# Beginning of a trunk kernel on one core: three token tiles counted singly, the first gate piece and the first query piece moved ahead of transposes

## The chip, the cores and the metric

The kernel runs on one core of a Trainium2 chip. A core has a matrix engine (TensorE, here PE), a vector engine (VectorE, DVE), an activation engine (ScalarE, ACT), a general engine (GpSimd, POOL) and a queue that issues transfers (SyncE, SP). Each engine runs its own instruction stream in order and waits for the others by semaphores. The metric is device time in microseconds; smaller is better. Before the change the median of three runs is 2776.46 us (2774.82 to 2777.8).

## The reference

One inference step of a two-layer trunk over 1152 tokens (1024 prompt frames, and 8 streams of 16 frames) of width 1024. Layer 0 mixes tokens with an mLSTM, layer 1 with a chunked MLP; each is followed by a SwiGLU feed-forward block. Only the very beginning matters here: the normalisation ahead of the mLSTM, its gates and its queries.

```python
def rmsnorm(x, g):
    xf = x.astype(jnp.float32)
    y = xf * lax.rsqrt(jnp.mean(xf * xf, axis=-1, keepdims=True) + EPS)
    return (y * g.astype(jnp.float32)).astype(x.dtype)

def mlstm_mixer(xn, state, w_in, b_gate, g_out, w_out):
    p = (xn @ w_in).astype(jnp.float32)
    q, k, v, o, gi, gf = jnp.split(...)          # widths 512, 512, 1024, 1024, 4, 4
    gates = soft_cap(jnp.concatenate([gi, gf], axis=-1) + b_gate)
    ...

def trunk(x, ...):
    for i in range(DEPTH):
        xn = rmsnorm(x, g_mix[i])
        y, (C, n, m) = mlstm_mixer(xn, ...)      # i = 0
        x = x + y
        x = x + swiglu(rmsnorm(x, g_ffn[i]), f_w_gu[i], f_w_down[i])
    return rmsnorm(x, g_final), ...
```

## The kernel before, in words

The 1152 tokens are nine tiles of 128 (numbered 0 to 8, the last one holds the running streams), in three groups of three tiles (TPG = 3, NG = 3). All products run in float32 precision as three passes: a weight or an activation is split into a rounded part (hi) and a remainder (lo), and hi x hi, lo x hi and hi x lo are summed. So PE needs, of a group, the transposed input xT, its rounded part xn_hi and its remainder xn_lo.

The beginning goes through these steps (line numbers of the kernel before):

- SP (L569) loads tiles 0, 1, 2, then the rows of gains (L576), the gate weights and the first query weights (L563), then tiles 3 to 8. Each tile counts on the semaphore of its group, x_loaded[g], and PE waits for all three tiles of a group.
- PE first turns a unit matrix 28 times with nothing to compute (L979), then transposes tile by tile (L999): 8 matmuls a tile, 4 for the lower half of the width and 4 for the upper one. The lower half is copied out of PSUM by DVE (`turned`, L2114), the upper one by ACT (L1602).
- PE transposes the gain rows (L984) after group 0, and DVE copies them (L2128); gains_ready says so.
- Of each group, ACT writes xn_hi in 8 pieces (L1611), and DVE follows piece by piece with xn_lo (`lower`, L2101). Between these pieces DVE does the copies of the next group, after the pieces that TURN_WITH names.
- `gate_piece(g)` (L960): for each of 8 pieces k, PE waits for xn_lo of group g and piece k, then runs 3 matmuls. `first_query(g)` (L923, through unit_piece) is 24 matmuls with the first query weights.
- PE's order before: turns of tiles 0-2, gains, turns of tiles 3-5, gate_piece(0), turns of tiles 6-8, first_query(0), gate_piece(1), first_query(1), gate_piece(2), the row sums (L1014), first_query(2).
- The row sums need the squares of every token: `row_squares(c)` (L1594) on ACT for the nine tiles, then a root (L1616), a reciprocal (L2137) and a diagonal matrix dmat (L2139) on DVE. Before, ACT does tiles 0 and 1 ahead of everything and the other seven after xn_hi of the last group.
- POOL splits weights. The gate weights take two short operations (L829, L833), a full unit takes one for hi (L820) and one for lo (L824), each 128 x 1024. The first query unit is split as soon as it has landed. The second unit waits for the last xn_lo of group 2.

At the end of the program a row of final gains is loaded, and in each of the four heads the state matrices (c_loaded) and the state vector (n_loaded) are loaded; each had a semaphore of its own.

## Time and profile before

| | before |
|---|---|
| median of 3 runs | 2776.46 us |
| lowest and highest run | 2774.82 and 2777.8 us |
| span of the profiled execution | 2775.2 us |
| its own time | the span, 2775.2 us; no other is given for it |
| busy: PE, DVE, ACT, POOL | 2748.4, 1516.6, 737.4, 1118.5 us |

The span runs from the first to the last instruction of one profiled execution. PE is busy 99% of it. "Clock" in the rows below is the share of TensorE's full speed that was granted: 1.00 is 2.4 GHz and 0.50 is 1.2 GHz. Busy time of PE includes matmuls at the half clock.

### The profile page before, as it was taken

To read this page: it belongs to the slowest core of one execution; us is meant where nothing else is said; L and a number is where in the kernel's file an instruction comes from. 1 tells how busy PE (TensorE), PEld (TensorE's weight loads), DVE (VectorE), ACT (ScalarE), POOL (GpSimd) and SP (SyncE) were. 2 spreads that over 40 slices of the span, in tenths; PEclk is the share of its full clock that TensorE was granted. 3 is DMA by queue.
4 is the path that set the end of the run, shared out by engine and by line. 5 is a ranking of instruction groups with operands and counts; after the bars stand their busy time and mean duration, and the time that the engine had idled before them with its cause. 6 is when DMAs were issued, how large, how long until landed. Compare 5 with 4: busy or idle time off the path is not lost.

```text
span 2775.2 us, 48475 instructions
## 1 busy us (share of the span) xinstructions
PE 2748.4 (99%) x18522; PEld 2705.9 (98%) x18522; DVE 1516.6 (55%) x2886; ACT 737.4 (27%) x1482; POOL 1118.5 (40%) x731
## 2 busy tenths in 40 slices
PE   9999999999999999999999999999999999999999
PEld 7898989899999999999999999999999999999999
DVE  4555362886555555556511465600575555555557
ACT  5302020452222222223411311300532222222224
POOL 4232223135444444444334143344244444444441
PEclk9999999999999999999999999999999999999999
DMA  3321212111111111111111121111111111111112
GB/s 108 90 71 41 71 48 70 41 39 46 45 46 45 45 45 45 45 45 53 31 47 39 54 59 35 37 53 38 46 31 46 45 45 45 45 45 45 45 46 88
DMA packets 188209, 139.39 MB, mean 50 GB/s; under 512 B 6899, under 2 KB 176715, under 8 KB 188108
## 3 DMA queue, kind: packets, MB, share of 16 engines
q1 hardware_dynamic: 188108, 137.96, 16.9%
q8 instruction: 73, 1.20, 0.2%
q14 instruction: 28, 0.23, 0.0%
HBM read 127.32 MB, written 10.62 MB: 50 GB/s over the span
## 4 chain that ended last, share of the span: by engine, by line
PE 90%; DVE 6%; ACT 2%; issue 1%; POOL 0%; SPq 0%; DMA 0%; DVEq 0%; ACTq 0%; POOLq 0%
PE ps L1274 33%; PE ps L923 23%; PE ps L1331 18%; PE ps L1406 7%; PE ps L1096 4%; PE ps L1468 1%; DVE xs_lo L2464 1%; DVE p_lo L2707 1%; PE ps L1514 1%; DVE xn_lo L2101 1%; PE ps L1216 1%; DVE state L2301 0%; PE ps L960 0%; ACT xs_hi L1721 0%; DVE xT L2447 0%
## 5 line engine op out<-in xcount | busy, mean ns | idle before, releaser
L1274 PE MATMUL ps<-xs_hi,w_lo 128*128 128x288 f32 x2496 | 740.0, 296 | 0.0
L1274 PE MATMUL ps<-xs_hi,w_hi 128*128 128x288 f32 x2496 | 738.9, 296 | 0.5 <-issue 0.5
L1274 PE MATMUL ps<-xs_lo,w_hi 128*128 128x288 f32 x2496 | 727.8, 292 | 0.0
L846 POOL TENSOR_TENSOR w_lo<-w_raw,w_hi 128x512 fp32r<-128x512 f32 x304 | 403.8, 1330 | 572.0 <-ACT w_hi L1709 572.0
L820 POOL TENSOR_TENSOR w_hi<-w_raw,ones 128x1024 fp32r<-128x1024 f32 x80 | 197.4, 2468 | 764.0 <-PE ps L923 525.6
L1274 PEld LDWEIGHTS ps<-xs_lo,w_hi 128*128 128x128 f32 x2496 | 475.8, 191 | 0.3
L1274 PEld LDWEIGHTS ps<-xs_hi,w_hi 128*128 128x128 f32 x2496 | 469.0, 188 | 1.4 <-issue 1.1
L1274 PEld LDWEIGHTS ps<-xs_hi,w_lo 128*128 128x128 f32 x2496 | 467.7, 187 | 0.0
L1709 ACT ACTIVATE w_hi<-w_raw 128x512 fp32r<-128x512 f32 x304 | 190.5, 630 | 778.8 <-POOL w_raw L872 244.3
L2447 DVE TENSOR_TENSOR xT<-xT,ps 128x384 f32<-128x384 f32 x528 | 285.8, 552 | 192.6 <-PE ps L1331 186.6
L1331 PE MATMUL ps<-hg_hi,w_hi 128*128 128x384 f32 x1008 | 339.0, 336 | 3.5 <-DVE hg_lo L2439 3.5
L1331 PE MATMUL ps<-hg_hi,w_lo 128*128 128x384 f32 x1008 | 338.7, 336 | 0.0
L1331 PE MATMUL ps<-hg_lo,w_hi 128*128 128x384 f32 x1008 | 338.7, 336 | 0.0
L923 PE MATMUL ps<-xn_hi,w_hi 128*128 128x384 f32 x768 | 259.9, 338 | 0.0
L923 PE MATMUL ps<-xn_hi,w_lo 128*128 128x384 f32 x768 | 258.1, 336 | 0.0
L923 PE MATMUL ps<-xn_lo,w_hi 128*128 128x384 f32 x768 | 258.1, 336 | 0.0
L824 POOL TENSOR_TENSOR w_lo<-w_raw,w_hi 128x1024 fp32r<-128x1024 f32 x80 | 197.2, 2465 | 6.3
L846 POOL TENSOR_TENSOR w_lo<-left_sum,w_hi 128x512 fp32r<-128x512 f32 x80 | 105.1, 1313 | 231.1 <-ACT w_hi L1709 231.1
L1331 PEld LDWEIGHTS ps<-hg_hi,w_hi 128*128 128x128 f32 x1008 | 189.5, 188 | 3.9 <-DVE hg_lo L2439 3.9
L1331 PEld LDWEIGHTS ps<-hg_lo,w_hi 128*128 128x128 f32 x1008 | 189.6, 188 | 0.0
L1331 PEld LDWEIGHTS ps<-hg_hi,w_lo 128*128 128x128 f32 x1008 | 189.5, 188 | 0.0
L1406 PE MATMUL ps<-w_hi,xn_hi 128*128 128x256 f32 x576 | 162.0, 281 | 0.7 <-DVE xT L2447 0.7
(332 smaller groups left out, 4953.6 us busy)
## 6 DMA issues: line engine op xcount, KB each, us to landing
w_raw<-in_f_w_gu_dram SPq DMA_DIRECT2D x88, 512.0 KB, 3.8
w_raw<-in_f_w_down_dram SPq DMA_DIRECT2D x44, 512.0 KB, 3.5
w_raw<-in_b_w_in_dram SPq DMA_DIRECT2D x32, 512.0 KB, 3.9
w_raw<-in_a_w_in_dram SPq DMA_DIRECT2D x24, 512.0 KB, 4.5
w_raw<-in_b_w_out_dram SPq DMA_DIRECT2D x16, 512.0 KB, 3.8
out_dram<-y_out SPq DMA_DIRECT2D x9, 512.0 KB
x_in<-in_x_prompt_dram SPq DMA_DIRECT2D x8, 512.0 KB, 6.2
c_nat<-in_state_C_dram SPq DMA_DIRECT2D x8, 512.0 KB, 8.5
```

The source lines that it names most:

```text
L820: nc.gpsimd.tensor_tensor(w_hi[s][:, :, :], w_raw[r][:, :, :], ones[:, :].unsqueeze(1).to_broadcast([P, KD, P]), ALU.mult)\
L824: nc.gpsimd.tensor_tensor(w_lo[s][:, :, :], w_raw[r][:, :, :], w_hi[s][:, :, :].bitcast(F32), ALU.subtract).then_inc(split, 1)
L846: nc.gpsimd.tensor_tensor(left(layer, w_lo, pos), src, left(layer, w_hi, pos).bitcast(F32), ALU.subtract).then_inc(left_lo, 1)
L923: ins = pe.matmul(out, w[slot][:, k, :], x(k), start=(first and n == 0), stop=(last_one and n == total - 1))
L1096: ins = pe.matmul(bank(b, DV), x[:, kk, c * P:(c + 1) * P], wide(w[W_HEADS.slots[u]])[:, k, :], start=(kk == 0 and m == 0), stop=(kk == KD ...
L1216: ins = pe.matmul(bank(t, DV + 1), q_blk[:, b, :], c_smp[:, b, :], start=False, stop=(b == DEC_B - 1))
L1274: ins = pe.matmul(out, left(layer, w, pos)[:, k, :], r[:, s, x, k, :], start=(first and k == 0 and m == 0), stop=(last_one and k == KH - 1 ...
L1331: ins = pe.matmul(bank(m), left(layer, w, pos + a)[:, j % KH, :], tok(r[:, a, :], g), start=(a == 0 and t == 0), stop=(a == 1 and t == 2))
L1406: ins = pe.matmul(bank(V_BANK[c], VW), x[:, kk, c * P:(c + 1) * P], wide(w[W_BV.slots[u]])[:, k, :], start=(kk == 0 and m == 0), stop=(kk ...
L1468: ins = pe.matmul(ps[6 + t % 2][:, k * P:(k + 1) * P], vs[:, c, f, :], mix[:, c // NP, q, :], start=True, stop=True)
L1709: act.activation(left(layer, w_hi, pos), src, ACT.Copy).then_inc(left_hi, 1)
L2447: dve.tensor_tensor(tok(xT[:, j, :], g), tok(xT[:, j, :], g), bank(b), ALU.add)\
```

## The change

- The loads of tiles 0, 1 and 2 get a semaphore each (X_PARTS); tiles 3-5 and 6-8 stay counted in threes. PE waits for the part of the tile it turns, ahead of each tile.
- On PE, gate_piece(0) moves ahead of the turns of tiles 3-5 (with the wait for gains_ready, the gate weights' split and its bank), and first_query(0) moves ahead of the turns of tiles 6-8.
- On DVE, the copies of tiles 3-5 no longer stand between the xn_lo pieces of group 0 but behind all eight. Those of tiles 6-8 stay between the pieces of group 1.
- On ACT, no squares stand ahead of the first copies; the squares of tiles 0, 1 and 2 come after xn_hi of group 0, the other six at the end.
- Two semaphores go: n_loaded is counted on c_loaded, and the final gains' row on rows_loaded.

```diff
+X_PARTS = [(0,), (1,), (2,), (3, 4, 5), (6, 7, 8)]
+def x_part(c):
+    return next(n for n, part in enumerate(X_PARTS) if c in part)
...
-TURN_WITH = [(2, 3, 4), (3, 4, 6)]
+TURN_WITH = [(), (3, 4, 6)]
...
-                    sp.dma_start(x_in[:, c, :], src).then_inc(x_loaded[g], 16)
+                    sp.dma_start(x_in[:, c, :], src).then_inc(x_loaded[x_part(c)], 16)
...
-                sp.dma_start(n_nat[:, :], n_in[bass.ds(h, 1)].rearrange("o b d -> (o b) d")).then_inc(n_loaded, 16)
+                sp.dma_start(n_nat[:, :], n_in[bass.ds(h, 1)].rearrange("o b d -> (o b) d")).then_inc(c_loaded, 16)
...
             for c in range(NT):
                 if c == TPG:
                     pe.wait_ge(rows_loaded, 16 * 5)
                     pe.transpose(ps[6][:, 0:G_ALL], gain_rows[:, :], ident[0:G_ALL, 0:G_ALL])\
                         .then_inc(gains_turned, 1)
-                if c == 2 * TPG:
+                    pe.wait_ge(gains_ready, 1)
                     pe.wait_ge(split, 1)
                     turned_in(GATE_BANKS[0], 2 * c)
                     gate_piece(0)
-                if c % TPG == 0:
-                    pe.wait_ge(x_loaded[c // TPG], 16 * TPG)
-                if c == TPG:
-                    pe.wait_ge(gains_ready, 1)
+                if c == 2 * TPG:
+                    first_query(0)
+                pe.wait_ge(x_loaded[x_part(c)], 16 * len(X_PARTS[x_part(c)]))
                 for half in range(2):
...
-            first_query(0)
             turned_in(GATE_BANKS[1])
             gate_piece(1)
...
-                pe.wait_ge(c_loaded, h * 32 + 32)
-                pe.wait_ge(n_loaded, h * 16 + 16)
+                pe.wait_ge(c_loaded, h * 48 + 48)
...
             for g in range(NG):
-                if g == 0:
-                    row_squares(0)
-                    row_squares(1)
                 for c in range(g * TPG, (g + 1) * TPG):
...
+                if g == 0:
+                    for c in range(TPG):
+                        row_squares(c)
-            for c in range(2, NT):
+            for c in range(TPG, NT):
                 row_squares(c)
...
                     if g < NG - 1 and k in TURN_WITH[g]:
                         turned(TPG * (g + 1) + TURN_WITH[g].index(k))
+                if g == 0:
+                    for c in range(TPG, 2 * TPG):
+                        turned(c)
```

PE around the turns of tiles 3-5, before: L999 are turns, L984 the gains, L960 the gate piece. The eight pieces k repeat the three L960 rows, each with its wait for n_lo.

```order
L999 MATMUL ps<-ident,x_in 128x128 [waits x_loaded0]
L999 MATMUL ps<-ident,x_in 128x128 x23
L984 MATMUL ps<-ident,gain_rows 128x64 [waits rows_loaded]
L999 MATMUL ps<-ident,x_in 128x128 [waits gains_ready,x_loaded1]
L999 MATMUL ps<-ident,x_in 128x128 x7
L960 MATMUL ps<-xn_hi,w_hi 8x384 [waits n_lo,xt_act,units_split]
L960 MATMUL ps<-xn_hi,w_hi 8x384 [waits n_lo]
L999 MATMUL ps<-ident,x_in 128x128 [waits xt_dve,x_loaded2]
```

The same place after the change (L1003 are turns, L989 the gains, L965 the gate piece, L928 the query piece):

```order
L1003 MATMUL ps<-ident,x_in 128x128 [waits x_loaded0]
L1003 MATMUL ps<-ident,x_in 128x128 [waits x_loaded1]
L1003 MATMUL ps<-ident,x_in 128x128 [waits x_loaded2]
L989 MATMUL ps<-ident,gain_rows 128x64 [waits rows_loaded]
L965 MATMUL ps<-xn_hi,w_hi 8x384 [waits xt_act,n_lo,units_split,gains_ready]
L965 MATMUL ps<-xn_hi,w_hi 8x384 [waits n_lo]
L1003 MATMUL ps<-ident,x_in 128x128 [waits x_loaded3]
L928 MATMUL ps<-xn_hi,w_hi 128x384 [waits xt_dve,units_split]
L1003 MATMUL ps<-ident,x_in 128x128 [waits xt_dve,x_loaded4]
```

The gate piece, with its waits for n_lo, now stands between the gains and the turns of tiles 3-5, and the query piece ahead of the turns of tiles 6-8.

DVE from the first copies to the xn_lo pieces of group 1, before (L2114 copies, L2101 xn_lo pieces):

```order
L2114 COPY xT<-ps 128x4x128 [waits xt_pe] x3
L2128 COPY gains<-ps 128x64 [waits gains_turned]
L2101 SCALAR_TENSOR_TENSOR xn_lo<-xT,gains,xn_hi 128x384 [waits n_hi,xt_dve,gains_ready]
L2101 SCALAR_TENSOR_TENSOR xn_lo<-xT,gains,xn_hi 128x384 [waits n_hi] x2
L2114 COPY xT<-ps 128x4x128 [waits xt_pe]
L2101 SCALAR_TENSOR_TENSOR xn_lo<-xT,gains,xn_hi 128x384 [waits n_hi]
L2101 SCALAR_TENSOR_TENSOR xn_lo<-xT,gains,xn_hi 128x384 [waits n_hi] x3
L2101 SCALAR_TENSOR_TENSOR xn_lo<-xT,gains,xn_hi 128x384 [waits n_hi,xt_dve]
```

And after (L2116 copies, L2103 pieces):

```order
L2116 COPY xT<-ps 128x4x128 [waits xt_pe] x3
L2130 COPY gains<-ps 128x64 [waits gains_turned]
L2103 SCALAR_TENSOR_TENSOR xn_lo<-xT,gains,xn_hi 128x384 [waits n_hi,xt_dve,gains_ready]
L2103 SCALAR_TENSOR_TENSOR xn_lo<-xT,gains,xn_hi 128x384 [waits n_hi] x7
L2116 COPY xT<-ps 128x4x128 [waits xt_pe] x3
L2103 SCALAR_TENSOR_TENSOR xn_lo<-xT,gains,xn_hi 128x384 [waits n_hi,xt_dve]
```

The eight pieces of group 0 now stand together, and the three copies of the next group behind them.

## Rows read from the trace of the kernel before

**Rows 1.** The page's part 4: shares of the chain of waits.
```profile
PE 90%; DVE 6%; ACT 2%; issue 1%; POOL 0%; SPq 0%; DMA 0%; DVEq 0%; ACTq 0%; POOLq 0%
```

**Rows 2.** The chain of waits, 0 to 110 us: start us, length us, what.
```profile
8.01 6.30 DMA x_in<-in_x_prompt_dram
...
14.36 4.51 PE ps L999 x24
18.87 4.17 PE ps L960 x24
23.04 2.62 PE ps L999 x24
25.66 4.18 PE ps L923 x24
...
42.35 1.96 PE ps L1014 x10
```

**Rows 3.** SP's timeline; then landings of tiles 0, 1, 2 (KB, us from issue).
```profile
0.82 1.35 SPq L569 DMA_DIRECT2D x_in<-in_x_prompt_dram  x3
...
x_in<-in_x_prompt_dram SPq DMA_DIRECT2D x1, 512.0 KB, 3.6
...
x_in<-in_x_prompt_dram SPq DMA_DIRECT2D x1, 512.0 KB, 4.7
...
x_in<-in_x_prompt_dram SPq DMA_DIRECT2D x1, 512.0 KB, 6.1
```

**Rows 4.** Timeline of PE: start us, us, engine, line [idle before <-releaser].
```profile
1.68 4.73 PE L979 MATMUL ps<-ident 128*128 128x128 f32 x28 [1.68 <-POOLq L770]
7.88 2.84 PE L999 MATMUL ps<-ident,x_in 128*128 128x128 f32 x24 [1.46 <-DMA x_in<-in_x_prompt_dram]
10.64 0.28 PE L984 MATMUL ps<-ident,gain_rows 64*128 64x64 f32 x1
```

**Rows 5.** Timeline of ACT.
```profile
9.95 1.55 ACT L1602 ACTIVATE xT<-ps 128x512 f32<-128x512 f32 x3
11.61 4.16 ACT L1611 ACTIVATE xn_hi<-xT,gains 128x384 fp32r<-128x384 f32 x8
...
27.02 4.17 ACT L1611 ACTIVATE xn_hi<-xT,gains 128x384 fp32r<-128x384 f32 x8 [0.72 <-DVE xT L2114]
...
31.09 1.04 ACT L1594 ACTIVATE sig_o<-x_in 128x1024 f32<-128x1024 f32 x1
```

**Rows 6.** Timeline of DVE: xn_lo pieces of group 0, of group 2, and dmat.
```profile
12.38 0.87 DVE L2101 SCALAR_TENSOR_TENSOR xn_lo<-xT,gains,xn_hi 128x384 fp32r<-128x384 f32 x1 [1.20 <-ACT xn_hi L1611]
...
13.17 2.72 DVE L2101 SCALAR_TENSOR_TENSOR xn_lo<-xT,gains,xn_hi 128x384 fp32r<-128x384 f32 x1
...
27.74 4.32 DVE L2101 SCALAR_TENSOR_TENSOR xn_lo<-xT,gains,xn_hi 128x384 fp32r<-128x384 f32 x8 [0.23 <-ACT xn_hi L1611]
...
40.37 1.36 DVE L2139 TENSOR_TENSOR dmat<-ident,r_v 128x1152 f32<-128x1152 f32 x1
```

**Rows 7.** Timeline of POOL: the split of the first query unit.
```profile
10.48 2.35 POOL L820 TENSOR_TENSOR w_hi<-w_raw,ones 128x1024 fp32r<-128x1024 f32 x1 [0.68 <-DMA w_raw<-in_a_w_in_dram]
12.91 2.56 POOL L824 TENSOR_TENSOR w_lo<-w_raw,w_hi 128x1024 fp32r<-128x1024 f32 x1
```

**Rows 8.** Timeline of POOL and of DVE, 52 to 56 us.
```profile
52.41 2.37 POOL L824 TENSOR_TENSOR w_lo<-w_raw,w_hi 128x1024 fp32r<-128x1024 f32 x1
...
53.59 1.24 DVE L2170 TENSOR_SCALAR num<-num 128x36 f32<-128x36 f32 x1
```

**Rows 9.** Stretches: length; busy (instructions) of PE, PEld, DVE, ACT, POOL; clock, DMA, GB/s.
```profile
11.53:14.94 3.41, 0.58 (x5) 0.58 (x6) 2.56 (x2) 3.33 (x7) 3.33 (x2) 1.00 1.02 414
14.94:18.36 3.42, 3.42 (x18) 3.42 (x17) 3.42 (x6) 2.03 (x4) 0.53 (x1) 0.50 0.96 341
...
1349.50:1353.00 3.50, 2.15 (x18) 2.15 (x19) 2.21 (x4) 1.26 (x2) 0.00 (x0) 0.99 0.00 0
1353.00:1356.40 3.40, 3.40 (x18) 3.40 (x17) 0.63 (x1) 2.70 (x7) 0.00 (x0) 0.50 0.00 0
```

More of the change, by code:

```diff
@@ L444, in build @@
         ident_ok, const_ok = sem("ident_ok"), sem("const_ok")
-        x_loaded = [sem(f"x_loaded{g}") for g in range(NG)]
+        x_loaded = [sem(f"x_loaded{n}") for n in range(len(X_PARTS))]
         rows_loaded = sem("rows_loaded")
@@ L485, in build @@
         wd_mm, wd_add = sem("wd_mm"), sem("wd_add")
-        c_loaded, n_loaded, c_stored = sem("c_loaded"), sem("n_loaded"), sem("c_stored")
+        c_loaded, c_stored = sem("c_loaded"), sem("c_stored")
         stored = sem("stored")
@@ L511, in build @@
         yt_pe, yt_act, yt_dve = sem("yt_pe"), sem("yt_act"), sem("yt_dve")
-        final_row_loaded = sem("final_row_loaded")
         block = ctx.enter_context(nc.Block())
@@ L745, in _ @@
             sp.dma_start(final_row, g_final[0:D // 2].unsqueeze(0).to_broadcast([P, D // 2]))\
-                .then_inc(final_row_loaded, 16)
+                .then_inc(rows_loaded, 16)
             for c in range(NT):
@@ L1589, in row_squares @@
             def row_squares(c):
-                act.wait_ge(x_loaded[c // TPG], 16 * TPG)
+                act.wait_ge(x_loaded[x_part(c)], 16 * len(X_PARTS[x_part(c)]))
                 if c >= 2:
@@ L2074, in scaled @@
                 if c == 0:
-                    dve.wait_ge(final_row_loaded, 16)
+                    dve.wait_ge(rows_loaded, 16 * 6)
                 dve.wait_ge(yt_pe, 2 * c + 1)
```

## The prediction

> **What bounds the kernel now.** I read the page first, then the chain of waits, then the timelines of the first 45 us. The reader is to see in the page's part 4 that PE holds 90% of the chain [rows 1]: from 14.36 us on PE has work at every moment of the beginning, and whatever moves its first 45 us earlier or later moves the whole program by as much, since nothing later waits for anything but PE's own progress. In the chain [rows 2] the reader sees where the beginning stands: a load until 14.3, then 24 turns (4.51), the gate piece of group 0 (4.17), 24 turns again (2.62 for the same work), a query piece (4.18), three more stretches of that size, and the row sums from 42.35 on. Two things are close under that chain. The diagonals that the row sums need are done at 40.37 + 1.36 = 41.73 [rows 6], 0.6 us ahead of PE. And the first 24 turns of the chain are slow because the clock was at 0.50 from 14.94 to 18.36 [rows 9], after PE had done nothing from 10.92 (the end of the gains' turn at 10.64 + 0.28 [rows 4]) to 14.36.
>
> So the end of the beginning is the later of two things: PE's own work, and the chain "turns of tiles 6-8, copies, xn_hi of group 2, squares, root, diagonals" on ACT and DVE. The measure of the change is when the row sums (42.35 before) start, and at what clock.
>
> **The first turns.** Tiles 0, 1 and 2 are issued from 0.82 on, one each 0.45 us, and land after 3.6, 4.7 and 6.1 us [rows 3]: at 4.4, 6.0 and 7.8. The idle turns end at 1.68 + 4.73 = 6.4 and the turns began at 7.88 [rows 4]. Counted singly, tile 0 can start at 6.3; a tile is 8 of the 24 turns that took 2.62 [rows 2], so 0.87, and tile 2 ends at 8.9. The gains' turn comes at 9.1 instead of 10.64, if their rows have landed (the trace bounds that only by 10.64). ACT no longer does two squares ahead of its copies (2 x 1.05, from 1.04 for one [rows 5]); its third copy ends at about 9.65 instead of 11.50 (9.95 + 1.55), the gains are there at 9.6, and xn_hi of group 0 starts at 9.75 instead of 11.61: 1.86 us earlier.
>
> **The xn_lo pieces of group 0: where this gain stops.** The first followed xn_hi by 12.38 - 11.61 = 0.77, so it is now due at 10.52. But in the rows DVE's first piece took 0.87 and its second 2.72, against 4.32 / 8 = 0.54 undisturbed [rows 6]. The second ends at 15.89, and POOL's lo split, 12.91 to 15.47 [rows 7], covers it all but the last 0.42; the first ends at 13.25, 0.42 after POOL's hi split ended at 12.83. So a piece that meets a split waits until it is over, then needs 0.42. The same is seen elsewhere: an operation on 36 elements took 1.24, ending just after a split of 52.41 + 2.37 = 54.78 [rows 8]. POOL's splits are released by a load and do not move. So I reckon: piece 0 due at 10.52, behind POOL's 10.48, done at 13.25 as before; piece 1 at 15.89 as before; pieces 2 to 7 at 0.53 each, since the copies have left: 19.06. If DVE wins the 0.04 us, POOL's work is pushed back by about as much as DVE gains, or one piece is saved: 18.5 at the earliest. Without such waiting the pieces would be done at 10.52 + 4.32 = 14.84.
>
> The Trainium skill (SBUF — State Buffer, Who interferes with whom) says that a DVE instruction with two SBUF inputs and a GpSimd instruction that reads SBUF exclude each other for the whole instruction, and that issue order decides who waits. Two rows above agree with it (2.72 and 0.87); by the rule the 0.04 us between 10.48 and 10.52 is a coin toss, worth about half a microsecond here.
>
> **The gate piece ahead of tiles 3-5.** It needs 4.17 / 8 = 0.52 of PE for each piece k, and its wait for xn_lo now stands ahead of the turns of tiles 3-5, whose data is there at 14.31 (8.01 + 6.30 [rows 2]). PE stands still from 9.3 to 13.3, does piece 0, and stands again until 15.95. At full clock it ends with the last piece, 19.1 + 0.52 = 19.6. But PE does no more between 11.53 and 14.94 than the 0.58 us it did before [rows 9], and then the clock fell to 0.50 for the stretch to 18.36. At half clock pieces 1 and 2 take 1.04 each (to 18.0), piece 3 ends at 18.7, the other four at 20.8. I take 20.8; ends 19.1 (no fall, DVE first) and 22.5 (half clock for a second such stretch).
>
> **From there to the row sums.** Turns of tiles 3-5: 20.8 + 2.62 = 23.4. Query piece 0: to 27.6 (its weights are split at 15.47, its bank is copied out at 23). The gate piece and the turns of 3-5 are thus done at 23.4, which before was 23.04: their 1.9 of half clock has only moved from the turns to the gate piece. And since the query piece now stands ahead of them too, the turns of tiles 6-8 start at 27.6 instead of 23.04. Is DVE or ACT later than PE there? xn_hi of group 1 starts behind the copies of tile 5, at 20.8 + 3.5 = 24.3; four xn_lo pieces are done at 24.3 + 0.77 + 2.16 = 27.2, before tile 6 comes (28.1). So from 27.6 everything runs as it did from 23.04: xn_hi of group 2 came 27.02 - 23.04 = 3.98 later [rows 2, 5], now at 31.6. From 27.02 to the diagonals at 41.73 it was 14.71 with seven squares; with six it is 13.66, so 45.25. PE itself has 2.62 + 4.17 x 3 after 27.6 and is there at 42.7, and now waits 2.5 us. Row sums at 45.3 instead of 42.35: 3.0 us later. The bounds of the gate piece's end carry over: +1.3 (19.1) to +4.7 (22.5).
>
> **The clock after the new wait.** The rows show two falls: after the 3.44 us without work, and in the middle of the program, where PE waited 1.5 us and ran one-column matmuls until 1351.5 and the clock was 0.50 from 1353.0 to 1356.4 [rows 9]. A wait of 2.5 us lies between these. A fall costs what it cost the turns, 4.51 - 2.62 = 1.9, at most; by the count of matmuls in the second stretch, half of 3.4 = 1.7. Bounds 0 and 1.9; I take 1.7, since the smaller of the two waits had a fall behind it. Behind the row sums stand only PE-bound pieces (8.3 us and more), so nothing hides it.
>
> **Costed at nothing.** The merged semaphores: the final row's load is long over when it is asked for, and the state vector follows the matrices on one queue; one wait less in each head is a few hundredths. The four waits more on PE are of the same size. SP issues the same transfers in the same order. POOL's second unit waits for the last xn_lo of group 2, now at 36.6 instead of 32.1; it is split by 41.6, and PE needs it at 51. This cover of 9 us would have to go before it costs.
>
> **Sum.** +3.0 + 1.7 = +4.7 us. On the profiled execution's span of 2775.2 this is 2779.9; the median of the runs is 1.3 above that span, so 2776.5 + 4.7 = 2781.2, given as 2781. Its own range: +1.3 (no falls) to +6.6 (long stretch at half clock in the gate piece, then a fall), 2777.8 to 2783.1.
>
> **Rivals.**
> 1. *DVE does not wait for POOL, not slower.* If pieces of group 0 run at 0.54 from 10.52, the gate piece ends at 15.4 at full clock, the turns of 6-8 start at 15.4 + 2.62 + 4.18 = 22.2 instead of 23.04, and the diagonals are there 0.8 + 1.05 = 1.9 earlier, at 39.8, ACT's chain still being the later one. The row sums start at 39.9 instead of 42.35, 2.4 earlier: 2774.1. With a fall behind PE's wait (now 2.6 us) 0.7 are left: 2775.8. It decides as soon as the last xn_lo of group 0 is there before 17.3, when the row sums would start at 42.3. For it: xn_hi is 1.9 earlier and the turns of 3-5 run at full clock. Against it: the 2.72 us of one piece.
> 2. *The clock stays low, slower beyond what can be told.* PE is idle from 9.3 to 15.95 but for half a microsecond; if the half clock holds for two such stretches under the gate piece, its end is 22.5, and with the fall behind the row sums' wait this is +4.7 + 1.7 = +6.4: 2782.9. For it: PE is emptier before the gate piece than before the turns then. Against: in both rows the clock was back after 3.4 us of work.
> 3. *The change does what it says and no more:* the gate piece fills PE's wait for the loads, but at half clock, which takes 1.7 of rival 1's gain: 0.7 earlier, 2775.8, or 1.0 later with a fall behind the row sums' wait too, 2777.5. Both are counted with rival 1.
>
> **How the numbers follow.** The forecast 0.70, rivals 1 and 3 together 0.12, rival 2 0.15, anything else 0.03. A measurement of this kernel can tell 0.2%, 5.55 us: below 2770.9 is faster, above 2782.0 slower. Rivals 1 and 3 are within it, rival 2 beyond it; of the forecast a sixth lies above +5.55. So slower 0.15 + 0.12 = 0.27, faster 0.02 for what I have not seen, within 0.71. The range must leave out no more than 2 in 10: from 2775.5, which leaves out the best end of rival 1, to 2784, which leaves out what is beyond rival 2.
>
> **What would show it.** In the profile of the changed kernel: the gains' turn at 9.1; xn_hi of group 0 at 9.75; an xn_lo piece of over 2 us while POOL splits; the last of group 0 at 18.5 to 19.1; L1003's second group not before 19.1 though its data is there at 14.3; a gap of some 2.5 us of PE ahead of the row sums; a clock of 0.50 behind it. Wrong: the turns of tiles 3-5 starting before 17 would break the step on POOL; row sums starting without a gap would break the one on ACT's chain; a clock of 1.00 after the gap takes 1.7 off.

## The result, and the profile after

| | before | changed |
|---|---|---|
| median of 9 runs each, us | 2777.16 (2774.82 to 2779.97) | 2785.45 (2782.96 to 2787.17) |
| profiled execution: span, us | 2775.2 | 2783.7 |

The ratio is 1.0025 [1.0017, 1.0034]. The medians differ by 8.3 us (the ratio by itself would be 6.9), where 4.7 had been forecast, and 2785.45 lies 1.5 us outside the range. The range was added to a median of three runs of before, 2776.46; over nine runs it is 0.7 higher. Eleven later runs of the same changed kernel gave 1.0016 [1.0007, 1.0025], +4.9 us (below). The profiled execution of the first series took 2785.53 us, its span 2783.7; it is 8.5 us longer than before's.

The page of the changed kernel, parts 1 (PE's share) and 4 (shares of the chain, as [rows 1]):

```profile
PE 2752.1 (99%) x18522; PEld 2707.5 (97%) x18522; DVE 1519.5 (55%) x2886; ACT 737.5 (26%) x1482; POOL 1118.5 (40%) x731
...
PE 88%; DVE 7%; ACT 2%; issue 1%; POOL 0%; DVEq 0%; ACTq 0%; POOLq 0%
```

Its chain of waits in the first 50 us, against [rows 2] (start, length, what):

```profile
1.68 5.12 PE ps L984 x28
6.80 2.63 PE ps L1003 x24
...
10.93 5.40 DVE xn_lo L2103 x2
...
16.38 5.07 PE ps L965 x21
21.45 2.62 PE ps L1003 x24
24.07 4.18 PE ps L928 x24
...
44.54 1.37 DVE dmat L2144
...
46.04 3.79 PE ps L1017 x10
```

The reader sees the moved pieces in their new places (L965 the gate piece, ahead of the turns L1003; L928 the query piece, ahead of the last turns) and two things that [rows 2] do not have: two DVE pieces of together 5.40 us that hold the gate piece, and row sums that start at 46.04 instead of 42.35 and take 3.79 instead of 1.96. The timelines of DVE, POOL and PE say why the first two pieces are so long and how long PE waits for them (columns as in [rows 4]):

```profile
10.93 2.74 DVE L2103 SCALAR_TENSOR_TENSOR xn_lo<-xT,gains,xn_hi 128x384 fp32r<-128x384 f32 x1 [1.04 <-ACT xn_hi L1610]
13.60 2.72 DVE L2103 SCALAR_TENSOR_TENSOR xn_lo<-xT,gains,xn_hi 128x384 fp32r<-128x384 f32 x1
...
10.91 2.35 POOL L825 TENSOR_TENSOR w_hi<-w_raw,ones 128x1024 fp32r<-128x1024 f32 x1 [0.73 <-DMA w_raw<-in_a_w_in_dram]
13.34 2.56 POOL L829 TENSOR_TENSOR w_lo<-w_raw,w_hi 128x1024 fp32r<-128x1024 f32 x1
...
13.82 0.48 PE L965 MATMUL ps<-xn_hi,w_hi 128*8 128x384 f32 x1 [4.20 <-DVE xn_lo L2103]
16.38 0.49 PE L965 MATMUL ps<-xn_hi,w_hi 128*8 128x384 f32 x1 [1.44 <-DVE xn_lo L2103]
46.04 3.79 PE L1017 MATMUL ps<-dmat,ones 128*128 128x128 f32 x10 [2.66 <-DVE dmat L2144]
```

Each DVE piece ends 0.4 us after one of POOL's splits (10.91 + 2.35 = 13.26, 13.34 + 2.56 = 15.90), as the prediction had it; a piece undisturbed takes 0.54. The stretches of the clock, as [rows 9] (length; busy of PE, PEld, DVE, ACT, POOL; clock, DMA, GB/s):

```profile
12.33:19.16 6.83, 3.90 (x12) 1.43 (x13) 6.83 (x8) 5.11 (x10) 3.49 (x2) 0.50 0.98 360
46.47:49.88 3.41, 3.41 (x10) 2.20 (x9) 0.55 (x1) 0.95 (x4) 0.00 (x0) 0.50 0.00 0
616.50:619.90 3.40, 3.40 (x12) 3.40 (x13) 1.27 (x3) 3.24 (x4) 0.91 (x1) 0.50 0.65 190
```

The first is twice as long as the stretch before, 14.94 to 18.36. The second halves the row sums' clock and begins 0.4 us after PE's wait. The third lies at a place that the change does not touch and where the clock stood at 1.00 before.

**Where 8.5 us went.** The same matmul is looked up in both profiles, and its start compared. The second matmul behind the row sums (L928, before L923) starts at 49.92 against 44.32: +5.6, of which +3.85 is the later start of the row sums (42.19 is the first of their matmuls before) and +1.75 their clock. At the wait near 616 us (616.32 against 610.60) it is +5.7. The fall there costs 1.8: the first matmul of the next loop (L1276) starts at 643.61 against 636.09, +7.5. A loop that both kernels have (L1406 before, L1408 now) starts with the same +7.5 (1337.72 against 1330.19) and ends with +9.3 (1549.23 against 1539.95): 1.75 more in this execution; in no other profile, of either kernel, was the loop slower than before's by more than 0.1 us, its fall of the clock left out. At the end before had a fall that the changed kernel hadn't (the stretch below), which gives 1.65 back. That makes the 7.6 by which PE's last matmul ends later (2770.89, now 2778.50); the last 0.9 of the span lies behind it, in the last stores. Twelve of the fifteen profiles have no such fall at the end, so the profile of before is on this point not a usual one. Before, near its end:

```profile
2766.00:2769.40 3.40, 3.40 (x18) 3.40 (x19) 0.93 (x2) 1.49 (x3) 0.00 (x0) 0.51 0.59 240
```

### The profile page after: what moved, and what is told of

It reads as the page before. It is cut to its first block, busy times and chain, and to the rows that moved or that the text cites. A ratio compares the mean times of both kernels' runs of the same rounds, so it can differ in the third digit from the quotient of the medians.

```text
span 2783.7 us, 48475 instructions
## 1 busy us (share of the span) xinstructions
PE 2752.1 (99%) x18522; PEld 2707.5 (97%) x18522; DVE 1519.5 (55%) x2886; ACT 737.5 (26%) x1482; POOL 1118.5 (40%) x731
## 4 chain that ended last, share of the span: by engine, by line
PE 88%; DVE 7%; ACT 2%; issue 1%; POOL 0%; DVEq 0%; ACTq 0%; POOLq 0%
PE ps L1276 33%; PE ps L928 23%; PE ps L1333 17%; PE ps L1408 7%; PE ps L1099 4%; PE ps L1470 1%; DVE xs_lo L2469 1%; DVE xn_lo L2103 1%; DVE p_lo L2712 1%; PE ps L1516 1%; DVE xT L2452 1%; PE ps L1218 1%; DVE state L2306 0%; DVE xs_lo L2462 0%; ACT xs_hi L1723 0%
## 5 line engine op out<-in xcount | busy, mean ns | idle before, releaser
L1276 PE MATMUL ps<-xs_hi,w_lo 128*128 128x288 f32 x2496 | 740.0, 296 | 0.0
L1276 PE MATMUL ps<-xs_hi,w_hi 128*128 128x288 f32 x2496 | 738.9, 296 | 0.7 <-DVE xs_lo L2462 0.5
L1276 PE MATMUL ps<-xs_lo,w_hi 128*128 128x288 f32 x2496 | 727.8, 292 | 0.0
L1276 PEld LDWEIGHTS ps<-xs_lo,w_hi 128*128 128x128 f32 x2496 | 475.7, 191 | 0.3
L1276 PEld LDWEIGHTS ps<-xs_hi,w_hi 128*128 128x128 f32 x2496 | 468.9, 188 | 1.6 <-issue 1.4
L1276 PEld LDWEIGHTS ps<-xs_hi,w_lo 128*128 128x128 f32 x2496 | 467.7, 187 | 0.0
L928 PE MATMUL ps<-xn_hi,w_hi 128*128 128x384 f32 x768 | 260.1, 339 | 0.0
L928 PE MATMUL ps<-xn_hi,w_lo 128*128 128x384 f32 x768 | 258.1, 336 | 0.0
L928 PE MATMUL ps<-xn_lo,w_hi 128*128 128x384 f32 x768 | 258.1, 336 | 0.0
L1408 PE MATMUL ps<-w_hi,xn_hi 128*128 128x256 f32 x576 | 162.9, 283 | 0.8 <-DVE xT L2452 0.8
```

The costliest lines, as they stand in the source:

```text
L928: ins = pe.matmul(out, w[slot][:, k, :], x(k), start=(first and n == 0), stop=(last_one and n == total - 1))
L1276: ins = pe.matmul(out, left(layer, w, pos)[:, k, :], r[:, s, x, k, :], start=(first and k == 0 and m == 0), stop=(last_one and k == KH - 1 ...
L1408: ins = pe.matmul(bank(V_BANK[c], VW), x[:, kk, c * P:(c + 1) * P], wide(w[W_BV.slots[u]])[:, k, :], start=(kk == 0 and m == 0), stop=(kk ...
```

## The experiments

Each kernel ran eleven times (the first series nine), beside the kernel before on the same chip. "Next piece" is the start of the second matmul behind the row sums in the profile of that kernel (44.32 before, 49.92 changed): what the beginning costs, clocks included.

| kernel | next piece, us | against 44.32 | measured ratio [95%] | us |
|---|---|---|---|---|
| changed, first series | 49.92 | +5.6 | 1.0025 [1.0017, 1.0034] | +8.3 |
| changed, again | 48.90 | +4.6 | 1.0016 [1.0007, 1.0025] | +4.9 |
| split later | 45.93 | +1.6 | 1.0009 [0.9999, 1.0018] | +2.8 |
| orders back | 45.04 | +0.7 | 1.0001 [0.9992, 1.001] | +0.9 |
| merges only | 45.52 | +1.2 | 0.9997 [0.9988, 1.0006] | -0.2 |
| turns in the gap | 49.00 | +4.7 | 1.0019 [1.001, 1.0028] | +5.1 |
| gate piece only | 47.73 | +3.4 | 1.0011 [1.0002, 1.002] | +2.9 |
| query piece only | 49.27 | +5.0 | 1.0014 [1.0005, 1.0024] | +5.8 |
| turns for the loads | 45.44 | +1.1 | 1.0 [0.9991, 1.0009] | +0.6 |
| split in the copies | 42.69 | -1.6 | 1.0 [0.9991, 1.0009] | -0.3 |
| before, with idle turns | 43.62 | -0.7 | 1.0005 [0.9996, 1.0014] | +1.1 |
| changed, with idle turns | 46.86 | +2.5 | 1.0012 [1.0003, 1.0021] | +3.5 |
| before, 51 turns late | 49.59 | +5.3 | 1.0025 [1.0016, 1.0034] | +5.9 |
| before, 25 turns late | 48.09 | +3.8 | 1.0012 [1.0003, 1.0021] | +3.5 |

The last column is the difference of the two medians; the ratio is not taken from the medians and can differ from it by a microsecond (1.0025 of 2777 us is 6.9, in the first row and in that of 51 turns). An interval is some 5 us wide, so most rows are not told apart; the second column is exact, but of one execution. In two rows it leaves out a part. In changed, again, the fall under the row sums reaches to 50.2, beyond this matmul; at the wait near 616 us this kernel is +5.3 (615.90 against 610.60), the first series' +5.7. In before, 25 turns late, PE waits 2.80 us at 110.7 instead of 1.3, and at 616 it is +5.4. The column's own scatter shows in the rows whose order of work is that of before (orders back, merges only): +0.7 and +1.2, with the data of tile 3 at 14.58 and 15.21 instead of 14.36.

### Does POOL's split hold DVE, and is that what the gate piece costs?

Split later: POOL's split of the first query unit waits for the eighth xn_lo piece, nothing else is changed.

```diff
- split_unit(W_HEADS, 0, u, (n_lo, KD * NG) if u == 1 else None)
+ split_unit(W_HEADS, 0, u, (n_lo, KD * (NG if u else 1)) if u <= 1 else None)
```

> The changed kernel, but POOL splits the first query unit only after the eight xn_lo pieces of group 0. Theory A (POOL's splits hold up the xn_lo pieces): no piece takes over 0.7 us, the last is done near 15.3 instead of 19.5; the gate piece ends near 16 (17 to 18 at half clock) instead of 21.3; the split runs from about 15.3 to 20.2, so the query piece starts near 20.3 instead of 24.07 and the turns of tiles 6-8 near 24.4 instead of 28.1, the row sums 3.7 us earlier than 46.0. Whole kernel: 3 to 4 us faster than the changed one, so 4 to 5 us over the kernel before. Theory B (the pieces are slow for another reason, such as the loads running at the same time): the pieces of 2.7 us stay and the time stays at +8 us over before or grows, since the query piece waits as well.

Measured: DVE's and POOL's timelines, and below them PE's part of the chain of waits.

```profile
10.47 4.32 DVE L2103 SCALAR_TENSOR_TENSOR xn_lo<-xT,gains,xn_hi 128x384 fp32r<-128x384 f32 x8 [1.05 <-ACT xn_hi L1610]
...
14.87 2.42 POOL L825 TENSOR_TENSOR w_hi<-w_raw,ones 128x1024 fp32r<-128x1024 f32 x1 [5.20 <-DVE xn_lo L2103]
```

```profile
11.23 5.90 PE ps L965 x24
17.13 2.62 PE ps L1003 x24
...
42.04 3.87 PE ps L1017 x10
```

With the split out of the way the eight pieces take 4.32 instead of 8.57 us, and the row sums start at 42.04 instead of 46.04: 4.0 us of the beginning hang on two operations of POOL. The step on POOL is shown. What is left, +1.6, is the halved clock of the row sums (3.87 for ten), which follow a wait of 2.7 us here too. The runs (+2.8) are below the 4 to 5 that were expected, which had been reckoned from the +8.3 of the first series. The Trainium skill (SBUF — State Buffer, Who interferes with whom) has the rule for it, an exclusive lock between DVE's second pair of ports and GpSimd; this pair of kernels agrees, with 2.74 and 2.72 us for pieces that take 0.54 alone.

### Which of the edits costs?

Orders back: PE's and DVE's orders as before; the single counting of tiles 0 to 2, ACT's later squares and the merged semaphores stay.

```diff
- TURN_WITH = [(), (3, 4, 6)]
+ TURN_WITH = [(2, 3, 4), (3, 4, 6)]
- (PE) wait for the gains and gate piece when c == TPG; first_query(0) when c == 2 * TPG
+ (PE) wait for the gains when c == TPG; gate piece when c == 2 * TPG; first_query(0) behind the loop
- (DVE) for c in range(TPG, 2 * TPG): turned(c)   # directly behind the xn_lo of group 0
```

> The changed kernel with the orders of PE and DVE as before; the singly counted tiles, the later squares on ACT and the merged semaphores stay. Theory A (the two moved pieces cost the time): the turns of tiles 3-5 start at 14.4 again, those of 6-8 at 23, the row sums at 42.4 or a little earlier: within 1 us of the kernel before, up to +2 if the longer wait for the loads (from 9.4 to 14.4) has a longer stretch at half clock behind it. Theory C (what is after the first 50 us in the changed kernel, +2.9 us in the profiles, comes from the merged semaphores or from how the longer program lies): +3 us over before remains.

Merges only: the kernel before, with the state vector and the final row counted on their neighbours' semaphores.

```diff
- .then_inc(n_loaded, 16) ... .then_inc(final_row_loaded, 16)
+ .then_inc(c_loaded, 16) ... .then_inc(rows_loaded, 16)
```

> The kernel before with nothing but the merged semaphores (state vector on c_loaded, final row on rows_loaded). Theory A: no change, within 1 us of before. Theory C: +1.5 to +3 us, with the matmuls of line 1406 in the gated MLP at 0.353 us for three instead of 0.350 between 1360 and 1530 us, as in the profile of the changed kernel.

Both are not to be told from before (+0.9, -0.2). Their chains have [rows 2] again; of orders back:

```profile
14.58 5.02 PE ps L1003 x24
19.59 4.17 PE ps L965 x24
23.77 2.62 PE ps L1003 x24
...
43.07 1.96 PE ps L1018 x10
```

The 0.5 us more in the first turns is a stretch at 0.50 of 6.8 us here (from 12.3) against 3.4 before; merges only, which has before's order of work, had 6.8 too (from 12.6). So the long stretch is not owed to the change; what is owed to it is what lies under the stretch. Counting the tiles singly, with ACT's squares later, buys nothing that the runs can show: PE waits for tile 3 in any case.

Gate piece only: first_query(0) is back behind all turns. Query piece only: the gate piece is back behind the turns of tiles 3 to 5, the query piece still ahead of those of tiles 6 to 8.

```diff
  gate piece only
-                 if c == 2 * TPG:
-                     first_query(0)
+             first_query(0)
  query piece only: the edits of "orders back" for the gate piece and for DVE, and
                  if c == 2 * TPG:
                      first_query(0)
```

> The changed kernel with first_query(0) back behind the turns of tiles 6-8; the gate piece of group 0 stays ahead of the turns of tiles 3-5. Theory A: the turns of tiles 6-8 start at 24.1 instead of 28.1, but xn_hi of group 1 still starts at 24.8, and DVE takes tile 6 only behind its fourth xn_lo piece (27.7), so xn_hi of group 2 starts near 31.2 instead of 32.2 and the row sums near 45.0 instead of 46.0; PE's wait there shrinks from 2.6 to 1.6 us, and the fall of the clock behind it may go: 1 to 2.7 us faster than the changed kernel, 5.5 to 7 over before. Rival D (the query piece ahead of the turns is what costs): all of the 4.2 us come back, 4 over before or less.

> The changed kernel with the gate piece back behind the turns of tiles 3-5 (DVE's copies between the xn_lo pieces as before), but first_query(0) still ahead of the turns of tiles 6-8. By the timeline of the run with both orders back: turns of 3-5 from 14.6 to 19.6, gate piece to 23.8, query piece to 27.9, turns of 6-8 from 27.9, xn_hi of group 2 at 31.9, row sums near 45.6 with a wait of 2.5 us and a fall of the clock behind it: 4 to 6 us over before. Rival E (only the gate piece behind POOL's splits costs): the time of before, within 1 us.

The chains of waits, gate piece only above, query piece only below:

```profile
15.92 6.10 PE ps L965 x21
22.02 2.63 PE ps L1001 x24
...
26.08 2.21 DVE xn_lo L2102 x4
...
45.52 2.20 PE ps L1016 x10
```

```profile
14.95 4.32 PE ps L1004 x24
19.27 4.17 PE ps L965 x24
23.44 4.18 PE ps L928 x24
27.62 0.45 PE ps L1004 x4
...
45.41 3.85 PE ps L1018 x10
```

With the gate piece alone the last turns start at 22.02 + 2.63 = 24.65 instead of 28.25, yet the row sums only at 45.52 instead of 46.04: DVE's copies of tiles 6 to 8 now stand behind group 1's four pieces and start at 26.08 + 2.21 = 28.29, 0.4 us ahead of the 28.72 of the changed kernel. With the query piece alone the first turns are at 14.95, and the row sums start at 45.41, behind a wait of 2.7 us and with a fall (3.85 for ten). Each of the two moves makes the row sums 3.2 to 3.3 us later than before by itself (42.19), and both together 3.85: they delay the same thing, the copies of tiles 6 to 8, on which ACT's and DVE's long chain to the diagonals hangs. Of the gate piece alone, no fall follows its shorter wait of 1.6 us, as its windows show:

```profile
40.00:45.50 5.50, 3.95 (x23) 1.83 (x22) 1.57 (x2) 3.71 (x7) 1.74 (x1) 1.00 0.33 97
45.50:48.90 3.40, 3.38 (x18) 2.87 (x19) 1.10 (x3) 2.06 (x7) 0.92 (x1) 1.00 0.00 0
```

The measured +2.9 and +5.8 fit the +3.4 and +5.0 of the profiles, but their intervals overlap. The query piece came as expected (4 to 6 over, row sums near 45.6). Of the gate piece alone, 5.5 to 7 had been expected; +2.9 is the time that its rival D named (4 or less). The trace decides against D all the same: if the query piece ahead of the turns were what costs, the row sums would be back near 42, and they start at 45.52.

### What are the falls of the clock worth?

Turns in the gap: the changed kernel, with 20 turns of the unit matrix into a bank that is free, ahead of the row sums.

```diff
+ turned_in(7)
+ for n in range(20):
+     pe.transpose(ps[7][:, n % 4 * P:(n % 4 + 1) * P], ident[:, :], ident[:, :])
```

> The changed kernel with 20 idle turns (20 x 0.109 = 2.2 us) on PE in its wait ahead of the row sums. Theory A (the wait of 3 us there lets the clock fall): the clock stays at 1.00 behind the wait, the row sums start at 46.0 as before and end 1.7 us earlier: 1.7 us faster than the changed kernel, +6.6 over before. Rival (the fall comes from what was before the wait, or the turns delay the row sums): no gain, or up to 1 us slower.

Changed, with idle turns: such turns in all three of its waits (36 ahead of the gate piece's first part, 16 ahead of its second, 20 ahead of the row sums). Before, with idle turns: 28 of them while it waits for tile 3.

> The changed kernel with idle turns in all three waits of PE: 36 ahead of the gate piece, 16 between its pieces 0 and 1, 20 ahead of the row sums. It shows the change without the clock. Theory A: the gate piece ends at 19.7 with the xn_lo pieces, the turns of 6-8 start at 26.4, xn_hi of group 2 at 30.4, the row sums near 44.1, and no fall in the first 60 us: 1.5 to 2.5 us over before, against 5 to 8 of the changed kernel. Rival (the order alone costs all of it): still 5 us or more over before.

> The kernel before with 28 idle turns (3.05 us) on PE in its wait for tiles 3-5, nothing else. Theory A (the half clock behind that wait is part of what the kernel before pays): no fall near 15, the turns of tiles 3-5 take 2.6 instead of 4.5 to 5.0 us, the turns of 6-8 start near 21.4, the row sums near 40.8 instead of 42.2 (43.4 where the fall lasted longer): 1.5 us faster than before. Rival (ACT's squares hold the row sums): less than 0.5 us.

The row sums in the chains of turns in the gap, and of changed with idle turns:

```profile
46.76 2.23 PE ps L1020 x10
```

```profile
16.24 3.87 PE ps L968 x21
...
44.62 2.23 PE ps L1025 x10
```

and the stretch from 5 to 50 us of changed with idle turns:

```profile
5.00:50.00 45.00, 44.57 (x309) 36.66 (x308) 26.21 (x39) 32.84 (x63) 15.49 (x18) 1.00 0.40 131
```

The row sums take 2.23 instead of 3.79 (2.20 and 1.96 are what they take elsewhere at full clock): the fall behind the wait is worth 1.6 to 1.8. The rest of the gate piece takes 3.87 instead of 5.07, and the row sums start at 44.62: with no fall in the first 50 us the change still costs 2.5 there, and +3.5 in the runs. So of +5.6 some 2.5 are the order of work and the waits, some 3 the clock; against before with its own fall held off (43.62) the order's share is 3.2. These shares are read from single profiles. The runs do not confirm a gain by idle turns: +3.5 is 1.4 below the kernel run again, within the intervals, and 1.5 to 2.5 had been expected. Turns in the gap measured +5.1 (6.6 expected), no better than the kernel run again. Its profile has reasons of its own: the row sums were at full clock but started late, at 46.76, and the fall at 616 was there too; whether that holds for its other ten runs is not shown. In before, idle turns saved 0.7 in the beginning where 1.5 had been expected: with the clock kept, PE is there earlier and waits 0.3 us for the diagonals. The runs (+1.1) show no gain.

### Why is it more than the beginning? Later falls, or scatter

In the first series 8.3 us stood against 5.6 in the beginning. One idea was that a later start by itself shifts the waits that come afterwards and makes the clock fall there. Before, 51 (25) turns late: the kernel before, with 51 (25) idle turns ahead of its row sums, so that everything behind is later by 5.6 (2.7) us, without a wait of PE.

```diff
+ turned_in(7)
+ for n in range(51):      # 25 in the other
+     pe.transpose(ps[7][:, n % 4 * P:(n % 4 + 1) * P], ident[:, :], ident[:, :])
```

> The kernel before with 51 idle turns (51 x 0.109 = 5.6 us) on PE ahead of the row sums: everything behind them starts as late as in the changed kernel, and nothing else is changed. Theory A1 (what the changed kernel loses behind its first 50 us is the clock falling at waits which both kernels have, because they lie elsewhere against the clock's own rhythm once the start is later): a fall near 616 us, 1.6 us more there, and 6.5 to 8 us over before in the runs. Theory A2 (it has nothing to do with the start being later): no fall at 616 and 5.4 to 5.8 us over before.

> The same with 25 idle turns, 2.7 us. Theory A1: whether a fall comes near 613 us changes with the delay, and the time over before differs from 2.7 by a fall's 1.6 us or not at all. Theory A2: 2.5 to 2.9 us over before.

The changed kernel once more, without an edit:

> The changed kernel once more, for what the first profile left open: of the 8.3 us, 5.6 stood in the first 50 us, 1.7 in a fall of the clock at 616 us behind a wait that both kernels have, and 1.5 in matmuls of line 1408 that ran 0.8% slower from 1360 to 1530 us. If those two are chance of one execution, another profile lacks one or both, and the 5.6 of the beginning stays; if they belong to the changed program, both are there again. Time: 6 to 8.5 us over before.

The chain of before, 51 turns late, around them and at 616, and one stretch of its windows:

```profile
42.04 5.57 PE ps L1012 x51
47.61 1.96 PE ps L1017 x10
...
616.00 25.23 PE ps L1334 x144
```

```profile
605.00:620.00 15.00, 13.26 (x94) 13.03 (x93) 11.78 (x27) 9.73 (x16) 2.74 (x2) 1.00 0.17 48
```

A pure delay of 5.6 us costs 5.9: as much as it is, and no fall at 616, though this place was then as late as in the changed kernel (616.00 against 616.32) and PE's wait there as long. The profile of 25 turns has this wait end at 616.00 too, with no fall; its runs gave +3.5 for an expected 2.5 to 2.9, and its beginning is +3.8, with 6.8 us at half clock from 13.2. Nor did the other runs of 51 turns lose to the clock: the mean of their granted clocks is 0.9979, that of before beside them 0.9980, and one more fall of 3.4 us in each would take 0.0006 (an estimate: half of 3.4 in 2780). So a later start alone does not bring the falls. The same wait in the changed kernel and in before (timeline of PE; the changed one above):

```profile
616.32 0.56 PE L1333 MATMUL ps<-hg_hi,w_hi 128*128 128x384 f32 x1 [1.75 <-DVE hg_lo L2444]
```

```profile
610.60 0.44 PE L1331 MATMUL ps<-hg_hi,w_hi 128*128 128x384 f32 x1 [1.73 <-DVE hg_lo L2439]
```

Waits of 1.75 and 1.73 us, the first with a fall behind it, the second without; in changed, again, and in split later it is 1.74, with a fall in the one and none in the other. The fall stood in three profiles (changed, again, turns in the gap) and in none of the other twelve, among which two have PE's changed order too (split later; changed, with idle turns). Whether the order brings it or chance does is not settled.

Changed again measured +4.9, where 6 to 8.5 had been expected. Its profile has the fall at 616 and not the slow loop, and ends where the first one's does (last matmul at 2778.59 against 2778.50), with a beginning 0.4 us earlier and a stretch of 6.8 at 0.50 from 1357 instead. But this profiled execution, 2785.61 us, was the longest of its eleven, 2.65 above their median, and does not stand for them. The granted clock of the runs says the same: its mean is 0.9962 over the nine runs of the first series and 0.9968 over the eleven. By this the first series spent some 1.7 us more on the half clock (an estimate: 0.0006 of 2780), half or more of the 2.5 between the two medians. The two measurements, +8.3 (4.7 to 9.4) and +4.9 (1.9 to 6.9), overlap; a value near 6 fits both, the beginning in the profiles (+5.7 and +5.3 by the wait at 616), and the delayed kernels.

### Is there a better version?

Turns for the loads: orders back, POOL's split later, 40 idle turns while PE waits for tile 3. Split in the copies: the same, but DVE's order as in the changed kernel, so that POOL's split lies beside copies from PSUM and not beside group 1's xn_lo, and ACT does two squares instead of three behind xn_hi of group 0. Of both, 2 us less than before had been expected.

```diff
+ (both) split_unit(..., (n_lo, KD * (NG if u else 1)) if u <= 1 else None)
+ (both) if c == TPG: 40 x pe.transpose(ps[7]..., ident, ident)
  (split in the copies)
- for c in range(TPG):            # the squares of tiles 0 to 2
+ for c in range(TPG - 1):        # of tiles 0 and 1; the rest behind
```

> A try at a faster kernel: the changed kernel with both orders back, POOL's split of the first query unit behind the xn_lo pieces of group 0, and 40 idle turns (4.4 us) on PE while it waits for tiles 3-5. Theory A: the clock stays at 1.00, turns of 3-5 from 14.4 to 17.0, gate piece to 21.2, turns of 6-8 from 21.2, row sums near 40.5 instead of 42.4 to 43.1: 2 us faster than before. Rival (the clock falls anyway, or PE waits for ACT's three squares in between): same as before.

> A second try at a faster kernel. PE's order as before, 40 idle turns while PE waits for tiles 3-5, two squares instead of three behind xn_hi of group 0, DVE's order as changed (eight xn_lo pieces of group 0 together, then the copies of tiles 3-5), and POOL's split of the first query unit released by the eighth piece, so that it lies beside those copies. In the first try the split lay on the pieces of group 1 (four in 6.35 us) and the row sums started at 43.2. Theory A: pieces of group 0 from 10.9 to 15.1, split from 15.1 to 20.0, pieces of group 1 from 20.0 at 0.53 each, xn_hi of group 2 near 25.7, row sums near 40.6: 2 us faster than before. If DVE and POOL did not block each other in this way, the first try's 6.35 us would be seen again and the time would stay.

DVE's and POOL's timelines, turns for the loads above, split in the copies below, and two lines of the latter's chain:

```profile
19.65 6.35 DVE L2106 SCALAR_TENSOR_TENSOR xn_lo<-xT,gains,xn_hi 128x384 fp32r<-128x384 f32 x4 [0.25 <-ACT xn_hi L1613]
...
19.48 2.40 POOL L825 TENSOR_TENSOR w_hi<-w_raw,ones 128x1024 fp32r<-128x1024 f32 x1 [10.03 <-DVE xn_lo L2106]
21.95 2.57 POOL L829 TENSOR_TENSOR w_lo<-w_raw,w_hi 128x1024 fp32r<-128x1024 f32 x1
```

```profile
10.92 4.32 DVE L2106 SCALAR_TENSOR_TENSOR xn_lo<-xT,gains,xn_hi 128x384 fp32r<-128x384 f32 x8 [1.05 <-ACT xn_hi L1613]
...
15.32 2.38 POOL L825 TENSOR_TENSOR w_hi<-w_raw,ones 128x1024 fp32r<-128x1024 f32 x1 [5.65 <-DVE xn_lo L2106]
...
18.65 3.54 DVE L2106 SCALAR_TENSOR_TENSOR xn_lo<-xT,gains,xn_hi 128x384 fp32r<-128x384 f32 x4 [1.23 <-ACT xn_hi L1613]
```

```profile
14.31 2.81 PE ps L1005 x24
...
40.62 2.05 PE ps L1020 x10
```

The first is the POOL step a second time: the split, moved carelessly, met four other pieces and made them 6.35 us instead of 2.2. Its row sums started at 43.2 and not near 40.5, and the gain did not come. The second leaves the gate piece's eight alone and meets only the first of the next four, which take 3.54 together, with nobody waiting for them; its row sums start 1.7 us ahead of before's; its span is 2772.8 against 2775.2, but 1.65 of these 2.4 are the fall near before's end, which it lacks. But its runs say 1.0 [0.9991, 1.0009]: a gain of 1.7 us is not to be told from none here, and it is not claimed as one.

## Why the prediction was wrong

The chain of causes in the first 50 us held, with terms a little too small. The step that failed is the one that put everything behind the row sums at nothing, with the sentence that nothing later waits for anything but PE's own progress.

1. *First turns.* Forecast: the gains' turn at 9.1, xn_hi at 9.75. Measured 9.35 and 10.17: right, 0.3 to 0.4 late, because the turns began at 6.80 instead of 6.3. They begin when the 28 idle turns end, and not with the loads: 18 of these took 0.21 us each, until 5.40, and the rest about half of that. How long the slow ones go on differs between executions, and where tiles are counted singly and PE goes on without a wait, the first turns start between 6.34 (split later) and 7.89 (turns in the gap).
2. *POOL's split.* Forecast: released by a load, at 10.48; the first piece within 0.04 us of it, the first two pieces held for 2.7 each. Measured: split at 10.91, DVE at 10.93, 2.74 and 2.72. That they met so closely again is luck: the load was 0.43 later, and DVE was late by as much for the other reason of item 1. The mechanism does not hang on it: in changed, again, the load is there 1 us earlier (split at 9.94), DVE comes at 11.10, and its first piece takes 1.60, until 0.4 us after the split, the second 2.72. Split later shows it by the edit.
3. *The gate piece's end.* Forecast 20.8, with the half clock from 14.94 to 18.36 as in [rows 9]. Measured 21.45, 0.65 later: 0.43 is the load, 0.2 the clock (from the second piece on 5.07 us instead of 4.85). The half clock began 2.6 us earlier and lasted 6.83 us, to 19.16. So what rival 2 named, two such stretches, came true, but the first of them lay for the most part under PE's own waits (PE was busy 3.90 of the 6.83 us), and it cost 0.2 and not the 1.7 up to 22.5. In changed, again, PE was busy 5.23 of 6.8 and the gate piece took 5.68, 0.8 more than the forecast. Two premises failed: that the fall comes at the same time as before (in the profiles with a fall there it comes between 11.23 and 14.94), and that the clock is back after 3.4 us. A gate piece that waits for DVE is not needed for the longer stretch: before, 51 turns late, had 6.8 us at 0.50 from 1356.3, with PE busy 6.77 of them. What decides the length stays open.
4. *From there to the diagonals.* Forecast: 24.5 us from the gate piece's end (20.8) to the row sums (45.3). Measured: 21.45 to 46.04, 24.6. Right to 0.1, and by the reason given: the turns of tiles 6 to 8, then ACT and DVE. PE waited 2.66 (forecast 2.5). Counted from 42.35, as the forecast did, the row sums are 3.7 later instead of 3.0; from 42.19, their first matmul by the timeline, 3.85.
5. *The clock behind the new wait.* Forecast a fall, +1.7. Measured 3.79 for what took 1.96, +1.75. Right. All four profiles with a wait of 2.7 us there have the fall; those with 1.6 (gate piece only) and 1.7 (turns for the loads) do not.
6. *Costed at nothing, in the beginning.* The merges (-0.2 measured, nothing to be told) and the late second unit: right.
7. *Costed at nothing, behind the row sums: the step that failed.* The forecast ends its sum at the row sums. In the runs of the first series 3.6 us more came out than forecast: 0.9 in the beginning (+5.6 for +4.7), 2.7 behind it. The profile has there +1.8 for a fall at a wait that both kernels have, +1.75 for a loop that ran slower in this execution only, -1.65 for a fall near the end that before had and the changed kernel had not, and 0.9 behind PE's last matmul. At 610 PE waited 1.73 us for DVE in before, at full clock behind it, and the forecast did not ask whether it stays so. Nor had the range room for the scatter between series: the two measurements of the changed kernel are 3.4 us apart, +8.3 and +4.9, and the second agrees with the forecast of +4.7. (Its 2782.96 is close to rival 2's 2782.9 by chance: it stands against a before of 2778.07, and rival 2 said +6.4.) How much of the first series' excess belongs to the change stays open; that a later start alone does not bring it, the 51 turns show.

Rival 1 (DVE does not wait) is refuted by the rows of 2.74 and 2.72; rival 3, the clock in the gate piece with no block, by the same.

## What to carry to other kernels

Before an operation with two inputs from SBUF is moved forward on DVE, look at what POOL does in that moment: here two splits of 2.4 us made two pieces of 0.54 last 2.7 each, and an order of the engines that brings them together pays for it wherever somebody waits for these pieces. Putting work into PE's wait for loads pays only if that work's own inputs are there before the loads are; otherwise the wait merely moves in front of turns on which the longest chain of other engines hangs. And a new wait of PE as long as here (2.7 us) is to be priced with the slower clock behind it (1.75 us), with a range that holds a stretch twice as long. A forecast of a few microseconds in 2777 also needs room for what differs between executions: the same kernel measured twice gave +8.3 and +4.9.

## What was not expected of the hardware

- After a wait of PE the clock was at 0.50 for 6.8 us in one execution and for 3.4 in another of nearly the same beginning (merges only: 6.8 from 12.6, of which 2.6 lay in the wait itself; before: 3.4 from 14.9). The fall in the middle of the program, 3.4 us long in before [rows 9], was 6.8 in five of the other profiles, with PE busy 6.2 to 6.8 us of it.
- Near 616 us waits of 1.74 and 1.75 us had a fall behind them in three profiles, waits of 1.73 and 1.74 at the same place in others none; ahead of the row sums one of 1.6 (gate piece only) and one of 1.7 (turns for the loads) had none, four of 2.7 all had one. At the shorter waits the length alone did not decide it; what did was not found.
- Turns of the unit matrix held the clock: with them in its waits the changed kernel's stretch from 5 to 50 us had a granted clock of 1.00.
- Copies from PSUM by DVE beside POOL's split were not slowed (0.69 each in split in the copies), in the same kernels in which operations on two SBUF inputs were.
